# Changing the order of token groups and projections in the front of a hybrid attention, convolution and MLP layer

## What was changed

The halo tiles 16 to 18 become the fourth group, and tiles 12 to 15 the fifth. A table `TILES` maps the position in the front to the tile, and the loads of x follow it. In the fourth group the order is GLU, queries, keys, and its values are put off: they follow the GLU of the fifth group. Blocks 3 and 4 of the convolution both become ready with the fifth group's GLU. Norms and turns of the context tiles start only after the seventh step of the fifth group, two `uload` steps go at once from there on, and fewer empty places stand ahead of the first convolution of block 3.

```diff
-GROUPS = [(0, 4), (4, 4), (8, 4), (12, 4), (16, 3)]
+GROUPS = [(0, 4), (4, 4), (8, 4), (16, 3), (12, 4)]
+TILES = [t0 + j for t0, n in GROUPS for j in range(n)]
...
-    return list(range(GROUPS[g][0], GROUPS[g][0] + GROUPS[g][1]))
+    first = sum(n for _, n in GROUPS[:g])
+    return list(range(first, first + GROUPS[g][1]))
...
-            steps = (ks + qs + us if g < 2 else us + ks + qs) + [("v", t0 + j) for j in range(ntl)]
+            vs = [("v", t0 + j) for j in range(ntl)]
+            if g < 3:
+                steps = (ks + qs + us if g < 2 else us + ks + qs) + vs
+            elif g == 3:
+                steps, halo_vs = us + qs + ks, vs
+            else:
+                steps = us + halo_vs + ks + qs + vs
...
-            if prep and k % every == 0:
+            if prep and k % every == 0 and (g < len(GROUPS) - 1 or k > 6):
...
-            if g >= len(GROUPS) - 1 and conv and conv[0] and conv[0][0] in ("convr", "convt"):
+            if g >= len(GROUPS) - 1 and conv and conv[0] and conv[0][0] in ("uload", "convr", "convt"):
...
-                        conv = loads + conv + [None] * max(0, 6 - len(conv))
+                        conv = loads + conv + [None] * max(0, (6 if g < len(GROUPS) - 1 else 2) - len(conv))
...
-                    g = group_of(t)
+                    g = group_of(TILES.index(t))
...
-                    src = x_d[i * 128:(i + 1) * 128, :] if i < NT else ctx_d[(i - NT) * 128:(i - NT + 1) * 128, :]
+                    src = x_d[TILES[i] * 128:(TILES[i] + 1) * 128, :] if i < NT else ctx_d[(i - NT) * 128:(i - NT + 1) * 128, :]
```

## The computation

```python
h  = modulate(rms_norm(x, g_norm1), sh1, sc1)
hc = modulate(rms_norm(ctx, g_norm1), csh1, csc1)
q, k, v, a, g = split(h @ w_in)            # 5 x 512 columns
k_c, v_c = k and v columns of hc @ w_in
y_na = neighbourhood_attention(q, k, v, k_c, v_c)   # 8 x 16 window + all context keys
u = a * sigmoid(g)                         # GLU
y_cv = silu(layer_norm(depthwise_conv(u, width 31)))
x = x + gt1 * (concat(y_na, y_cv) @ w_out)
h2 = modulate(rms_norm(x, g_norm2), sh2, sc2)
x = x + gt2 * conv_ffn(h2)                 # width-3 conv between up and gate
out = rms_norm(x, g_final)
```

## Where the time went without the edit

| | before |
|---|---|
| median of 3 runs | 1011.84 us (1006.66 to 1105.85) |
| the profiled execution's own time | 1011.14 us |
| its span on the slowest core (core 2) | 1010.0 us |
| spans of the 8 cores | 1000.9 to 1010.0 us |
| TensorE matmul busy | 872.1 us (86%) |
| VectorE busy | 705.3 us (70%) |
| ScalarE busy | 540.2 us (53%) |
| GpSimd busy | 411.2 us (41%) |

### One profiled run, no edit

The page is one execution under the profiler, slowest core; times in us unless marked ns, Lnnn a source line. Parts: engine busy times, 40 slices in busy tenths (PEclk is TensorE's granted clock), DMA queues, the critical chain, the costliest instruction groups (busy, mean ns, idle before and its releaser), DMA issues.

```text
span 1010.0 us, 20286 instructions; the slowest of 8 cores (1000.9 to 1010.0 us)
## 1 busy us (share of the span) xinstructions
PE 872.1 (86%) x6812; PEld 499.2 (49%) x6884; DVE 705.3 (70%) x1104; ACT 540.2 (53%) x877; POOL 411.2 (41%) x513
## 2 busy tenths in 40 slices
PE   0279999898666887979997999999999999999984
PEld 0234444345335766864554555555555555555542
DVE  4355475666586588754997877877866866866787
ACT  1023334334358777966666555555555555555764
POOL 3012122132012222300007757766756856754774
PEclk9999999999778899999999999999999999999997
DMA  8996242332355866913412415124214213400223
GB/s 168 168 203 160 71 114 76 81 93 44 105 110 75 127 82 94 122 34 120 142 45 50 66 21 79 27 37 59 32 22 69 38 17 38 63 11 1 84 100 152
DMA packets 58726, 80.78 MB, mean 80 GB/s; under 512 B 6145, under 2 KB 43265, under 8 KB 58626
## 3 DMA queue, kind: packets, MB, share of 16 engines
q0 software_dynamic: 42208, 41.76, 29.0%
q1 hardware_dynamic: 16418, 37.73, 12.3%
HBM read 99.38 MB, written 8.39 MB: 107 GB/s over the span
## 4 chain that ended last, share of the span: by engine, by line
PE 65%; DVE 13%; issue 8%; ACT 8%; DMA 4%; POOL 1%; DVEq 0%; another core or an unknown queue 0%; ACTq 0%; POOLq 0%
PE psbig L707 13%; PE psbig L714 13%; PE psbig L728 13%; PE psbig L516 11%; ACT sb_pT L790 4%; DMA sb_wmS<-w_mod 4%; PE psbig L633 4%; PE psbig L675 3%; PE psbig L601 3%; PE psbig L646 2%; DVE sb_xm L1061 1%; DVE sb_gl L1049 1%; ACT sb_gl L825 1%; PE psbig L557 1%; DVE sb_xm L1023 1%
## 5 line engine op out<-in xcount | busy, mean ns | idle before, releaser
L1140 POOL TENSOR_TENSOR sb_vl<-sb_vl,sb_v 128x410 f32<-128x410 f32 (+3 forms) x114 | 128.2, 1125 | 227.9 <-DVE sb_vl L1055 227.5
L707 PE MATMUL psbig<-sb_h2T,sb_wupg 128*128 128x412 bf16 (+3 forms) x912 | 172.7, 333 | 10.3 <-DVE sb_gl L1052 10.3
L714 PE MATMUL psbig<-sb_h2T,sb_wupv 128*128 128x412 bf16 (+3 forms) x912 | 172.8, 333 | 0.0
L728 PE MATMUL psbig<-sb_wdn,sb_hid 128*128 128x512 bf16 x663 | 158.4, 379 | 7.5 <-POOL sb_hid L1147 2.9
L516 PE MATMUL psbig<-sb_hT,sb_win 128*128 128x512 bf16 (+3 forms) x655 | 132.6, 354 | 15.8 <-DMA sb_win<-w_in 4.0
L1147 POOL TENSOR_TENSOR sb_hid<-sb_sl,sb_vl 128x410 bf16<-128x410 f32 (+3 forms) x114 | 127.4, 1118 | 24.8 <-POOL sb_vl L1140 24.3
L790 ACT ACTIVATE sb_pT<-psbig 128x896 bf16<-128x896 f32 (+1 forms) x136 | 118.1, 904 | 31.4 <-PE psbig L633 29.0
L707 PEld LDWEIGHTS psbig<-sb_h2T,sb_wupg 128*128 128x128 bf16 x912 | 88.3, 98 | 83.2 <-issue 11.6
L825 ACT ACTIVATE sb_gl<-psbig,sb_fcb,sb_fcw 128x410 f32<-128x410 f32 (+3 forms) x114 | 77.0, 676 | 96.9 <-PE psbig L707 96.9
L714 PEld LDWEIGHTS psbig<-sb_h2T,sb_wupv 128*128 128x128 bf16 x912 | 88.8, 99 | 65.5
L1061 DVE TENSOR_TENSOR sb_xm<-psbig,sb_xm 128x1024 f32<-128x1024 f32 x96 | 115.8, 1215 | 1.5 <-PE psbig L728 1.5
(11 more groups left out here) (133 smaller groups left out, 1233.1 us busy)
## 6 DMA issues: line engine op xcount, KB each, us to landing
sb_xt<-x SPq DMA_DIRECT2D x19, 512.0 KB, 4.9
sb_wm<-w_mod POOLq DMA_DIRECT2D x16, 512.0 KB, 6.0
sb_xr<-x SPq DMA_DIRECT2D x16, 512.0 KB, 3.7
out<-sb_xm SPq DMA_DIRECT2D x16, 512.0 KB, 2.7
sb_wdn<-w_down POOLq DMA_DIRECT2D x22, 256.0 KB, 4.5
sb_wupg<-w_up POOLq DMA_DIRECT2D x32, 128.0 KB, 3.1
sb_wupv<-w_up POOLq DMA_DIRECT2D x32, 128.0 KB, 3.1
sb_bst<-btab SPq DMA_DIRECT2D x8, 448.0 KB, 4.9
```

Of the source, the lines that this page charges most:

```text
L707: mm = T.matmul(PS[bg][:, 0:no + 2], wupg[s][:, kc, i * 128:(i + 1) * 128], h2T[:, kc, o0:o0 + no + 2], start=(kc == 0), stop=(kc == 7))
L714: mm = T.matmul(PS[bg + 1][:, 0:no + 2], wupv[s][:, kc, i * 128:(i + 1) * 128], h2T[:, kc, o0:o0 + no + 2], start=(kc == 0), stop=(kc == 7))
L728: mm = T.matmul(PS[b0 + half][:, :], hid[:, i, t * 128:(t + 1) * 128], wdn[s][:, i, half * 512:(half + 1) * 512], start=(i == 0), stop=(i ...
L1140: G.tensor_tensor(vl[k][:, 0:no], vl[k][:, 0:no], v2[k][:, 0:no], ALU.add).then_inc(g_va, 1)
```

## Measured

Run time went up by 1.5%.

| | before | after |
|---|---|---|
| median | 1010.92 us | 1026.32 us |
| lowest and highest | 1006.66, 1105.85 us | 1024.86, 1076.28 us |
| ratio, with its 95% interval | | 1.0149 (1.0109 to 1.0188) |
| spans of the 8 cores in the profiled execution | 1000.9 to 1010.0 us | 1016.7 to 1025.9 us |
| TensorE matmul busy, slowest core | 872.1 us | 886.3 us |

The change made the kernel 1.5% slower. Ratios rest on executions in which all cores ran at their usual clock: the run without block 3's copies has two of these (its trace comes from a third execution, in which cores 2 and 3 ran slower, though not in the stretch read here), and the old order without blocks 3 and 4 has one, so both are read by their traces. The two busy times of TensorE cannot be compared directly, since the trace of the kernel before holds 72 matmul records fewer (6812 against 6884).

What follows compares the result with a forecast made beforehand. TensorE was taken to set the pace where the change acts. Gains of 9 to 10 us less losses of 7 to 8 us gave about 2 us net, from 1,011 to 1,009 us, range 1,000 to 1,017.

Steps and rivals of the forecast that it cites:

- The gain at block 4: In the old last group block 4 waits 6.6 us for VectorE's L971 of block 3; half comes back, 3 to 4 us.
- The gain of about 4 us of holes and low clock around it: Around block 4's wait in the last group, longer projections beside the blocks give back about 4 us of holes and low clock.
- that of 2 us at the boundary of the groups near 190 us: At the 190 us boundary only three tiles are now turned, which gains 2 us.
- The loss of 5 to 6 us that the GLU of tiles 12 to 15 waits for VectorE's work in the halo group ahead of it: Fourth group, tiles 16 to 18: about 23 us of TensorE work against about 30 us on VectorE; next GLU waits 5 to 6 us.
- The loss of 2 us at the blocks: Blocks 3 and 4 start after the GLU of 12 to 15; block 4's sums come later, about 2 us less fills the tail.
- The tail of 20 us from those sums to the first softmax exponential: From block 4's sums (278.24 us) to 298.33 us a serial VectorE chain of 20 us stays, with about 2 us less fill.
- The strongest way to the other side: Blocks 3 and 4 finish so late behind the GLU that block 4's statistics come 12 us later: 1,021 us.

## Review

### Why the prediction missed

The prediction said 1,009 us, in a range of 1,000 to 1,017, with no change to be measured; the kernel took 1026.32 us, 1.49% more than before (interval 1.09 to 1.88%). Of the loss, 14.0 us lie between the channel mean of convolution block 1, at 175 us in both kernels, and the first matmul of attention: 120.2 us before, 134.2 us after. The main cause is that convolution block 3 can no longer start before the last group's GLU, and its input, copied within the on-chip memory, is then waited for with almost nothing to fill the time: with these copies left out, the distance is 126.3 us, so 7.9 of the 14.0 us go. The other 6.1 us stay without the copies, and they come from the new order of groups and steps: with blocks 3 and 4 left out of both kernels, the new order is still 6.0 us behind the old one (97.3 against 91.3 us), 4.3 us of it in holes of TensorE and 1.7 us in matmuls that took longer.

- The gain at block 4 (twelve to fifteen projections beside the blocks give back half of its wait for VectorE's normalisation of block 3) was right in size. The wait fell from 6.6 to 3.1 us.
- The gain of about 4 us of holes and low clock around it, and that of 2 us at the boundary of the groups near 190 us, did not come. The low clock moved and grew. It was 0.76 from 257 to 277 us; now it is 0.88 and 0.85 from 183 to 235 us and 0.76 from 247 to 257 us, and over the whole distance on one core it fell from 0.93 to 0.88. At the boundary near 190 us the waits grew from 2.8 us to 5.0 us: short matmuls meet the same VectorE and ScalarE work there.
- The loss of 5 to 6 us that the GLU of tiles 12 to 15 waits for VectorE's work in the halo group ahead of it: the net size holds. Waits up to the last GLU rose from 5.3 to 11.2 us, and 2.2 us of this rise are those at the boundary. The holes are not places that any TensorE work fills, though: the last GLU was written 61.1 us behind block 1's mean, 65.1 us with three projections more at the end of that group, and 68.2 us with these ahead of its queries and keys.
- The loss of 2 us at the blocks (both start only after that GLU, so block 4's sums come about two steps nearer the context tiles) is the step that failed. The sum counted steps in the list and took each block to start when its place came. Block 3 had its place right behind the GLU it needs, and sixteen copies had to be issued and to land in between: 11.6 us from the last GLU to the first convolution matmul, with 5.9 us of TensorE work in them. The wait was 5.71 us and the low clock behind it 2.3 us more; this term of 8 us was missing from the sum. The change had itself cut the empty places that keep this distance from six to two, and the prediction gave that no price. Block 4's sums came 15.4 us later (276.5 to 291.9 us, mean of the cores).
- The tail of 20 us from those sums to the first softmax exponential stays: right, 19.2 before and 18.2 us after. But it was emptier. TensorE waited 11.4 us in it instead of 8.0, which paid back the 3.5 us won at block 4.
- The strongest way to the other side, as the prediction had it, was this outcome: sums 12 us later and 1,021 us. It was named and then left outside the range, although it followed from the same list of steps.

The prediction's sum was 2 us of gain. With the missing 8 us in and the two gains of 4 and 2 us out it comes to 12 us of loss, against 14.0 measured.

With block 3 freed of its need for the last group's GLU, the copy wait went and block 4's sums came 11.0 us earlier, but attention started only 4.2 us earlier. In that list VectorE's copies of the context keys all came behind block 4's normalisation, TensorE waited 6.7 us for them, and the way from the sums to attention grew from 17.2 to 24.2 us. So a time alone does not tell what a dependence costs when an edit also changes how the steps interleave behind it.

What was not tried is the new order with the six empty places kept. The list then has four more projections between the last GLU and block 3, 7.6 us at 1.89 us each, more than the wait of 5.7 us; but blocks 3 and 4 then end later against the context tiles, and no run shows what is left of the gain.

The larger part of the copies' delay was their issue on SyncE, eight in a row in 9.32 us; the last one landed 2.45 us after its issue began. For a transfer on the GpSimd path, the Trainium skill (DMA: Bandwidth & Descriptors, section Anatomy of one DMA) puts the fixed part at about 2 us, most of it completion. The last copy, though issued by SyncE, is near that. The pieces behind the copy wait took 2.93 and 2.83 us instead of 1.57 and 1.90. This agrees with the Trainium skill (TensorE: Matmul & The Clock Gate, section HAM oscillation), which warns that an engine that waits for data starts the next piece cold.

### What to carry to other kernels

Before a producer is moved later in a shared list, write down for each of its consumers how much work of the busiest engine lies between the two, and set against it the issue and landing of any copies between them (11.6 us from the GLU to the first matmul here). Empty places in a list are such a distance: price them before they are cut, and test the cut in the order in which they act; in the old order here the same cut changes nothing in the list. Price a hole of several microseconds on TensorE with the slow matmuls behind it: 5.7 us of waiting cost 8.0. Put fill where it does not stand ahead of work that another engine is waiting for: three projections at the end of the halo group left a wait of 3.3 us, and the same three ahead of its last turns one of 6.5 us.

### What the hardware showed beyond that

The issue of copies is not free when many go out at once. The eight of block 3 took 9.32 us on SyncE, single ones from 0.58 to 2.06 us, while GpSimd issued its eight in 4.41 us, at 0.55 to 0.61 us each. From issue to landing the sixteen took between 2.4 and 6.3 us. It was much the same before the change: there the eight of block 4 took 9.8 us on SyncE on the same core, hidden behind another wait. Over the whole kernel on core 5 (duration in ns, lowest, median, highest), the kernel before and then the changed one:

```profile
L506 SPq DMA_DIRECT2D sb_u<-sb_ub x40: 585/817/2256, 88.9 to 254.3; - x40
```

```profile
L514 SPq DMA_DIRECT2D sb_u<-sb_ub x40: 585/1077/2223, 88.0 to 270.4; - x40
```

The median moved much, but short and long issues lie on either side of it, and the forty together took 42.2 us before and 44.7 us after.

Behind the wait of 3.3 us for VectorE's copy of the keys in the halo group the matmuls were slow for a while too. The line below joins 8 matmuls of 384 and 40 of 512 columns; at the rates seen in the same trace at the full clock (4.15 us for 24 of 384, 5.34 us for 24 of 512) they would take 10.3 us, so that wait cost an estimated 2.6 us on top:

```profile
215.52 12.86 PE L524 MATMUL psbig<-sb_hT,sb_win 128*128 128x384 bf16 x48 [3.27 <-DVE sb_kT L917]
```
